# Cached attention: one sequence's turned keys kept together, its scores as eight 512-column products

## The chip, the cores and the metric

The kernel runs on one core of a Trainium2 chip, as one launch. The metric is the device time of that launch in microseconds (us). The median of three runs before the change is 1607.65 us (1607.25 to 1613.51).

## The reference

The reference is one inference step of a two-layer decoder on 512 prompt tokens and 8 sampled sequences of 8 tokens each, in float32. Each layer projects its tokens once, and four groups of heads work on the columns of the projection: a gated chunk MLP (A), retention (B), mLSTM (C) and forgetting attention (D). Their outputs are normalised, merged and projected by `w_out`; a residual and a norm follow, then a mixture of experts.

The change touches group D for the sampled sequences only. Each of them attends to 2,048 cached positions, whose keys, values and log forget gates lie in pages:

```python
def fox_sample(q, k, v, logf, k_past, v_past, lf_past):
    t = q.shape[1]
    suffix = (lax.cumsum(lf_past, axis=1, reverse=True) - lf_past).transpose(0, 2, 1)
    cn = jnp.cumsum(logf, axis=1).transpose(0, 2, 1)
    lp = jnp.einsum('bqhd,bkhd->bhqk', q, k_past) * scale + cn[..., :, None] + suffix[..., None, :]
    ln = jnp.einsum('bqhd,bkhd->bhqk', q, k) * scale + cn[..., :, None] - cn[..., None, :]
    ln = jnp.where(jnp.tril(jnp.ones((t, t), dtype=bool)), ln, -jnp.inf)
    p = jax.nn.softmax(jnp.concatenate([lp, ln], -1), -1)
    return (jnp.einsum('bhqk,bkhd->bqhd', p[..., :n_past], v_past)
            + jnp.einsum('bhqk,bkhd->bqhd', p[..., n_past:], v))
```

There are 4 heads of 64 columns, so the queries of one sequence are 32 rows (4 heads x 8 tokens).

## The kernel before, in words

Each engine has its own instruction list, written out by hand, and the lists meet in counted semaphores. A layer first makes the projection `z` (line 2091 holds most of its products), then the attention stage, then the output projection (lines 2459 and 2463), a router and the experts.

The attention stage weaves four things into each other: retention over five token tiles (`B_STEPS`), mLSTM over the same tiles (`C_STEPS`), prompt attention in 16 blocks (`D_STEPS`), and, between their parts, the steps of cached attention. `cache_steps(n)` takes the next n of 72 steps (`CACHE_STEPS`), at the same places in the lists of TensorE, ScalarE and VectorE. So the order is fixed, and only the waits between the engines set the time. Some products without use (`keep_busy`, line 1979) are put where TensorE would wait.

Step u belongs to sequence i = u // 8 with g = u % 8, and at the same time to the softmax of sequence j = i - 1:

- Keys. GpSimd gathers a sequence's keys in two halves into `kbuf` (line 879) as soon as the transposes of the half before are done, and its values into `vbuf` (line 873). TensorE turns four 128x128 blocks into PSUM bank 0 (line 2235) and signals `e_kps`; ScalarE copies them into `kTs` (`e_ksb`). `kTs` are two slots of 512 columns in `ring`, used in turn.
- Scores. In the next step TensorE multiplies that slot by the sequence's masked queries `qz` (line 2198): four products of 128 columns, one for each 32-row strip of bank 1, and signals `e_row`. The two pairs of heads add up in turn, so eight steps give a strip 512 columns.
- Softmax of sequence j. At g = 0 ScalarE copies bank 1 (`copy_scores`, `e_rsb`) and TensorE makes the scores of the new keys (line 2244). At g = 1 TensorE turns the copied scores (line 2208) and VectorE adds the forget terms `sfx` and takes the maximum (line 1527); g = 2 to 5 spread the maximum over the partitions (lines 2250 and 2256), at g = 6 ScalarE takes the Exp, and at g = 7 TensorE multiplies by the values (line 2217: 16 products of 256 columns in the four strips in turn) and adds up the weights (line 2222).

A float32 product is two instructions (passes) on TensorE, a transpose is one. A cache step's four transposes take as their place in the softmax the block k = 4 r + a of the key rows: turned row block a of step r stands in strip a, columns of r.

SyncE (SP) issues the loads. At the stage's start it loads the sampled states, then the five tiles of `x`, the layer's token rows (line 763: from the inputs in layer 0, from `kept` in layer 1). It then waits for retention and mLSTM to end, stores their states (lines 767, 771 and 772), loads the first half of `w_out` after the last key transposes (line 780), the norm's parameters after the last prompt block (line 777) and the second half of `w_out` after the last values (line 785). `x` is next read by the residual (line 1782), after the first output product. While the projection ran, `x` held row sums (`row_sum`); between that and the reload nothing else uses it.

Of the kernel before, what the change touches and what calls it, by code (L numbers as in the profile page):

```python
# [10 lines left out]
ACT = mybir.ActivationFunctionType  # L11
# [3 lines left out]
P = 128  # L15
# [3 lines left out]
DEC_BATCH = 8  # L19
# [5 lines left out]
HEADS = 4  # L25
HD = 64
GW = HEADS * HD
# [10 lines left out]
NP = NT - 1  # L38
# [17 lines left out]
KPP = PAST_LEN // P  # L56
# [13 lines left out]
SLAB = 512  # L70
# [31 lines left out]
def summed(pair, name):  # L102
# [18 lines left out]
    "c_t": 5, "c_mt": 5, "c_gin": 5, "c_kd": 5, "c_sw": 5, "c_cd": 5, "d_dg": 4, "d_ncr": 4, "d_lgx": 16, "d_y": 4,  # L121
    "rms_s": 3, "merged": 3, "m_sb": 10, "y_free": 5, "o_var": 5, "ln_n": 5, "r_lg": 1, "r_e2": 1, "r_picked": 3,
    "planned": 2, "n_mean": 5, "n_done": 5, "xT_ps": 20, "z_ps": N_UNITS[0], "ws_ps": 2, "gate_ps": 1, "a_ps": 1, "d_cum": 1,
    "e_T": 1, "e_cumps": 1, "b_T": 5, "e_kps": 64, "b_sc": 5, "e_row": 64, "b_out": 5, "b_up": 4, "e_psum": 8,
    "e_s": 8, "e_mt": 8, "e_bc": 8, "qm_ps": 2, "km_used": 8, "e_pv": 8, "c_T": 5, "c_row": 5, "c_sc": 5, "c_last": 5,
    "c_out": 5, "c_up": 5, "d_T": 4, "d_row": 4, "d_lg": 16, "d_pT": 16, "d_o": 16, "m_ps": 10, "e_fin": 1, "o_ps": 5,
    "r_ps": 5, "r_pos_ps": 3,
# [116 lines left out]
def decoder(nc, d):  # L244

    ctx = ExitStack()
    with ctx:
# [20 lines left out]
        x = sb("x", [P, NT, D_MODEL])  # L268
# [22 lines left out]
        kept = nc.dram_tensor("kept", (TOK, D_MODEL), F32, kind="Internal").ap()  # L291
        expert_rows = nc.dram_tensor("expert_rows", (AREA, D_MODEL), F32, kind="Internal").ap()

        ps = ctx.enter_context(nc.psum_tensor("ps", [P, 8, SLAB], F32))
# [20 lines left out]
        def carve(tensor, start, *dims):  # L315

            n = int(np.prod(dims))
            v = tensor[:, start:start + n]
            if len(dims) == 2:
                v = v.rearrange("p (a b) -> p a b", b=dims[1])  # L320
            if len(dims) == 3:
                v = v.rearrange("p (a b c) -> p a b c", b=dims[1], c=dims[2])
            return v
# [33 lines left out]
        HQ = HEADS * DEC_SEQ  # L357
        r01 = ring[:, 0:2, :].rearrange("p s c -> p (s c)")
        xs = [carve(r01, i * NK * HQ, NK, HQ) for i in range(2)]
        pp = [carve(r01, (2 + i) * NK * HQ, NK, HQ) for i in range(2)]  # L360
        kTs = [carve(r01, 2176 + i * SLAB, SLAB) for i in range(2)]
        srow = [carve(r01, 3200 + i * SLAB, SLAB) for i in range(2)]
        qz = carve(r01, 4224, PAIRS, DEC_BATCH, HQ)
        newb = carve(r01, 4736, DEC_BATCH, HEADS, DEC_SEQ)
        kTn = carve(r01, 4992, PAIRS, NS)
        sfx = carve(r01, 5120, DEC_BATCH, KPP, HEADS)
        lfg = carve(r01, 5632, DEC_BATCH, KPP, HEADS)
# [55 lines left out]
        x_words = x[:, :, :].rearrange("p t c -> p (t c)")  # L423
# [17 lines left out]
        ln1 = ring[:, 2, 2 * D_MODEL:4 * D_MODEL]  # L441

        CACHE_STEPS = 8 * (DEC_BATCH + 1)

        B_STEPS, C_STEPS, D_STEPS = (1, 1, 1), (1, 1, 2, 1), (1, 1)
        MT, BC, NEW = 0, P, 420
        CU = HEADS * (HD + 1)
        rows = [P] * NP + [NS]
# [211 lines left out]
        def sync_layer(sp, layer):  # L660
# [89 lines left out]
            for b in range(DEC_BATCH):  # L750
                at = slice(b % 2 * HD, (b % 2 + 1) * HD)
                for st, to in (("state_ret", rs[at, b // 2, :, :]), ("state_mlstm_c", cs[at, b // 2, :, 0:HD])):
                    sp.dma_start(to, d[st][L, b].rearrange("o h d e -> d (o h) e")).then_inc(s_in, 16)
                sp.dma_start(cs[at, b // 2, :, HD:HD + 1].rearrange("p h o -> p (h o)"), d["state_mlstm_n"][L, b].rearrange("o h d -> d (o h)"),
                             allow_slow_non_contiguous=True).then_inc(s_in, 16)
            for t in tiles:
                if layer > 0:
                    row = kept[t * P:t * P + rows[t], :]
                elif t < NP:
                    row = d["x_prompt"].rearrange("o s n -> (o s) n")[t * P:(t + 1) * P, :]  # L760
                else:
                    row = d["x_sample"].rearrange("b s n -> (b s) n")
                sp.dma_start(x[0:rows[t], t, :], row).then_inc(s_x1, 16)
            sp.wait_ge(b_state, upto(b_state, NT))
            for b in range(DEC_BATCH):
                at = slice(b % 2 * HD, (b % 2 + 1) * HD)
# [11 lines left out]

            sp.wait_ge(e_kps, upto(e_kps, 8 * DEC_BATCH))
            sp.dma_start(w_out[0], w_out_l[:, :, 0:SLAB]).then_inc(wout_in, 16)  # L780
            sp.wait_ge(d_pT, upto(d_pT, NP * HEADS))
            load_ln(ln1[:, 0:D_MODEL], "ln1_g")
            load_ln(ln1[:, D_MODEL:], "ln1_b")
# [135 lines left out]
        def scalar_layer(act, layer, due, own):  # L919
# [6 lines left out]
            def f(out, in_, fn, **kw):  # L926
                return nc.scalar.activation(out, in_, fn, **kw)  # L927
# [50 lines left out]

            def copy_scores(j):

                act.wait_ge(e_row, upto(e_row, 8 * j + 8))
                if j >= 2:
                    act.wait_ge(e_s, upto(e_s, j - 1))
                f(srow[j % 2], ps[:, 1, :], ACT.Copy).then_inc(e_rsb, 1)

            def cache_step(u):

                i, g = u // 8, u % 8
                if i < DEC_BATCH:
                    act.wait_ge(e_kps, upto(e_kps, u + 1))  # L990
                    if u >= 2:
                        act.wait_ge(e_row, upto(e_row, u - 1))
                    f(kTs[u % 2], ps[:, 0, :], ACT.Copy).then_inc(e_ksb, 1)
                if g == 0 and i > 0:
                    copy_scores(i - 1)
                if g == 6 and i > 0:
                    act.wait_ge(e_xs, upto(e_xs, i))
                    if i > 2:
                        act.wait_ge(e_pv, upto(e_pv, i - 2))
                    f(pp[(i - 1) % 2], xs[(i - 1) % 2], ACT.Exp).then_inc(e_p, 1)  # L1000
# [210 lines left out]
        def vector_layer(dve, layer, due, own):  # L1211
# [3 lines left out]
            def link(ins, sem=None):  # L1215

                sem = sem or chain_v
                ins.then_inc(sem, 1)
                dve.wait_ge(sem, own(sem))

            def tt(out, a, b, op):
                return V.tensor_tensor(out, a, b, op)  # L1222
# [15 lines left out]
            def key_terms():  # L1238

                dve.wait_ge(e_cumps, upto(e_cumps, 1))  # L1240
                link(V.tensor_copy(sfx[:, :, KPP - 1, :], ps[:, 5, 0:DEC_BATCH * HEADS].rearrange("p (b h) -> p b h", h=HEADS)), e_cumsb)
                for k in range(KPP - 2, -1, -1):
                    link(tt(sfx[:, :, k, :], sfx[:, :, k + 1, :], lfg[:, :, k + 1, :], ALU.add))

            def add_bias(of, i):
                at, t = UNITS[of][i]
# [723 lines left out]
        def tensor_layer(pe, layer, due):  # L1970
# [217 lines left out]
            kv = kbuf[:, :].rearrange("p (k c) -> p k c", k=KPP)  # L2188
            vv = vbuf[:, :].rearrange("p (k c) -> p k c", k=KPP)

            def cache_scores(u):

                r, pair, j = u // 2 % 4, u % 2, u // 8
                pe.wait_ge(e_ksb, upto(e_ksb, u + 1))
                if u % 8 == 0 and j >= 1:
                    pe.wait_ge(e_rsb, upto(e_rsb, j))
                for a in range(4):
                    m = mm(ps[a * HQ:(a + 1) * HQ, 1, r * P:(r + 1) * P], qz[:, pair, j, :], kTs[u % 2][:, a * P:(a + 1) * P],  # L2198
                           start=(pair == 0), stop=(pair == 1))
                m.then_inc(e_row, 1)  # L2200

            def turn_scores(j):
# [8 lines left out]
            def cache_values(j):  # L2211

                pe.wait_ge(v_in, upto(v_in, 16 * (j + 1)))
                pe.wait_ge(e_p, upto(e_p, j + 1))
                for k in range(KPP):
                    a = k % 4
                    mm(ps[a * HQ:(a + 1) * HQ, 3, 0:GW], pp[j % 2][:, k, :], vv[:, k, :], start=(k < 4), stop=(k >= KPP - 4 and a > 0))
                c = COLS["d_v"]
                mm(ps[0:HQ, 3, 0:GW], pp[j % 2][0:NS, KPP, :], zt[0:NS, NP, c:c + GW], start=False, stop=True)
                pe.wait_ge(e_lf, upto(e_lf, j + 1))  # L2220
                for a in range(4):
                    m = mm(ps[a * HQ:(a + 1) * HQ, 3, GW:GW + 1], ptot, T("ones")[:, 0:1], start=True, stop=True)
                m.then_inc(e_pv, 1)

            def cache_step(u):
# [3 lines left out]
                if i < DEC_BATCH:  # L2229
# [4 lines left out]
                    for a in range(4):  # L2234
                        m = tr(ps[:, 0, a * P:(a + 1) * P], kv[:, g // 2 * 4 + a, g % 2 * P:(g % 2 + 1) * P], idn)  # L2235
                    m.then_inc(e_kps, 1)
                if u >= 1 and u <= 8 * DEC_BATCH:
                    cache_scores(u - 1)
                if j >= 0 and g == 0:
                    if j > 0:  # L2240
                        pe.wait_ge(e_xs, upto(e_xs, j))
# [416 lines left out]
```

## Time and profile before

| | before |
|---|---|
| median of three runs | 1607.65 us |
| span of the profiled execution | 1596.3 us |
| its own time, taken as its span and the 11.4 us that the median has more | 1607.7 us |
| TensorE (PE) busy | 1420.5 us, 89% |
| VectorE (DVE) busy | 752.8 us, 47% |
| ScalarE (ACT) busy | 315.0 us, 20% |
| GpSimd (POOL) busy | 132.5 us, 8% |
| attention stage, layer 0 | about 206 to 470 us |
| attention stage, layer 1 | about 984 to 1246 us |

Times within the profile are microseconds from the span's start. PEld is the loading of weights into TensorE, which runs beside its products. A row of the timeline gives start, length, engine, line, operation, operands, count, and in square brackets how long the engine was idle before it and what ended that, where it was long enough to show. The chain that ended last is followed back from the last instruction; a piece of it is the time that the chain spends there. PEclk is the granted TensorE clock as a share of 2.4 GHz.

### The profile page before, as it was taken

How to read it: one execution, taken by the hardware profiler on the slowest of the kernel's cores; microseconds unless marked ns; L12 is line 12 of the kernel's file. 1: busy time of each engine (PE TensorE's matmuls, PEld its weight loads, DVE VectorE, ACT ScalarE, POOL GpSimd, SP SyncE). 2: the span in 40 equal slices, each digit the busy share in tenths (PEclk: the TensorE clock that was granted, in tenths of full speed). 3: DMA queues.
4: the chain of work that ended last, by engine and by line, in shares of the span. 5: the costliest groups of instructions: out<-in, count | busy, mean ns of one | idle time of the engine just before them, and what ended most of it. 6: DMA issues, size and time to landing. Idle time of an engine off the chain costs nothing.

```text
span 1596.3 us, 20123 instructions
## 1 busy us (share of the span) xinstructions
PE 1420.5 (89%) x7652; PEld 797.8 (50%) x7652; DVE 752.8 (47%) x1550; ACT 315.0 (20%) x653; POOL 132.5 (8%) x118
## 2 busy tenths in 40 slices
PE   8999988888989879999599999878989996999980
PEld 6454455555554535544246554645656444445540
DVE  4586544765674431111526764467468525111116
ACT  1010022332320111211211001333334001211112
POOL 0000200100000050000200020000100002300002
PEclk9999988899979879999799999989998996999995
DMA  9319663357542349999702322543883305799985
GB/s 298 106 35 285 212 192 121 133 144 167 156 174 61 132 157 384 405 409 392 265 20 108 106 88 82 183 171 117 144 162 132 108 1 237 270 405 405 411 323 178
DMA packets 138448, 314.48 MB, mean 197 GB/s; under 512 B 52100, under 2 KB 83844, under 8 KB 117252
## 3 DMA queue, kind: packets, MB, share of 16 engines
q1 hardware_dynamic: 110384, 195.30, 34.7%
q0 software_dynamic: 12672, 86.51, 17.9%
q10 hardware_dynamic: 15316, 31.62, 5.5%
q8 instruction: 51, 0.84, 0.2%
q14 instruction: 25, 0.20, 0.0%
HBM read 266.05 MB, written 47.35 MB: 196 GB/s over the span
## 4 chain that ended last, share of the span: by engine, by line
PE 64%; DVE 14%; issue 14%; DMA 4%; ACT 2%; POOL 1%; ACTq 0%; POOLq 0%; DVEq 0%; SPq 0%
PE ps L2091 15%; PE ps L2459 7%; PE ps L2131 6%; PE ps L2527 4%; DVE ring L1222 3%; PE ps L2235 3%; PE ps L2074 2%; DVE z L1222 2%; DMA kbuf<-in_cache_k,idx_k 2%; PE ps L1979 2%; PE ps L2534 2%; PE ps L2564 2%; PE ps L2198 2%; PE ps L2164 1%; PE ps L1990 1%
## 5 line engine op out<-in xcount | busy, mean ns | idle before, releaser
L1222 DVE TENSOR_TENSOR z<-z,ps 128x512 f32<-128x512 f32 (+1 forms) x118 | 68.3, 600 | 290.1 <-ACT z L927 208.2
L2091 PE MATMUL ps<-ring,x 128*128 128x512 f32 x400 | 177.1, 600 | 0.0
L927 ACT ACTIVATE ring<-ps 128x512 f32<-128x512 f32 (+2 forms) x186 | 96.0, 539 | 345.5 <-PE ps L2235 171.8
L2527 PE MATMUL ps<-ring,z 128*128 128x512 f32 x304 | 140.3, 616 | 1.7 <-ACT z L927 1.6
L927 ACT ACTIVATE z<-ps 128x512 f32<-128x512 f32 (+3 forms) x137 | 71.6, 535 | 343.8 <-PE ps L2527 129.9
L2091 PEld LDWEIGHTS ps<-ring,x 128*128 128x128 f32 x400 | 75.7, 191 | 93.1 <-issue 92.7
L2235 PE MATMUL ps<-tab,kbuf 128*128 128x128 f32 x512 | 87.2, 297 | 10.6 <-ACT ring L927 4.5
L2527 PEld LDWEIGHTS ps<-ring,z 128*128 128x128 f32 x304 | 58.0, 196 | 70.2 <-issue 69.2
L879 POOL DMA_INDIRECT kbuf<-in_cache_k,idx_k x32 | 33.1, 1035 | 648.2 <-DVE small L1455 327.0
L2235 PEld LDWEIGHTS ps<-tab,kbuf 128*128 128x128 f32 x512 | 62.4, 151 | 24.4 <-issue 9.7
L2131 PE MATMUL ps<-ring,xT 128*128 128x512 f32 (+1 forms) x192 | 73.7, 543 | 0.8 <-ACT xT L927 0.8
L2091 PE MATMUL ps<-ring,xT 128*128 128x512 f32 x160 | 70.5, 593 | 0.0
L2534 PE MATMUL ps<-ring,z 128*64 128x256 f32 x608 | 69.8, 382 | 0.1
L1222 DVE TENSOR_TENSOR z<-ps,vbuf 128x512 f32<-128x512 f32 (+3 forms) x64 | 34.0, 532 | 73.8 <-PE ps L2131 38.8
L2564 PE MATMUL ps<-ring,z 128*128 128x512 f32 x152 | 68.6, 594 | 0.0
L927 ACT ACTIVATE xT<-ps 128x512 f32<-128x512 f32 (+3 forms) x88 | 38.7, 474 | 150.0 <-PE ps L1990 144.7
L1222 DVE TENSOR_TENSOR ring<-ps,ring 128x512 f32<-128x512 f32 (+5 forms) x84 | 38.6, 477 | 56.3 <-PE ps L2373 32.8
L1222 DVE TENSOR_TENSOR ring<-ring 128x32 f32<-128x32 f32 (+1 forms) x55 | 62.9, 1145 | 1.4
L2459 PE MATMUL ps<-kbuf,xT 128*128 128x512 f32 x128 | 60.2, 626 | 3.0 <-DVE xT L1222 3.0
L1979 PE MATMUL ps<-tab 128*128 128x512 f32 x84 | 50.7, 714 | 8.5 <-DVE small L1534 8.5
L2198 PE MATMUL ps<-ring 128*32 128x128 f32 x1024 | 57.3, 298 | 0.0
L2459 PE MATMUL ps<-ring,xT 128*128 128x512 f32 x128 | 56.2, 592 | 0.0
(278 smaller groups left out, 2022.0 us busy)
## 6 DMA issues: line engine op xcount, KB each, us to landing
ring<-in_w SPq DMA_DIRECT2D x114, 1024.0 KB, 9.6
ring<-in_w_in SPq DMA_DIRECT2D x16, 1024.0 KB, 5.9
expert_rows<-zero SPq DMA_DIRECT2D x1, 13056.0 KB, 54.1
expert_rows<-z ACTq DMA_DIRECT2D x19, 512.0 KB, 7.9
z<-expert_rows ACTq DMA_DIRECT2D x17, 512.0 KB, 10.9
ring<-in_w_in SPq DMA_DIRECT2D x4, 2048.0 KB, 13.7
z<-expert_rows ACTq DMA_DIRECT2D x19, 256.0 KB, 8.8
expert_rows<-z ACTq DMA_DIRECT2D x38, 128.0 KB, 6.0
```

The costliest lines, as they stand in the source:

```text
L879: pool.indirect_dma_start(kbuf[:, half * w:(half + 1) * w], None, ck, bass.IndirectOffsetOnAxis(idx_k[:, half, b:b + 1], 0)).then_inc(k_in ...
L927: return nc.scalar.activation(out, in_, fn, **kw)
L1222: return V.tensor_tensor(out, a, b, op)
L1979: mm(ps[:, bank, :], idn, T("dec"), start=True, stop=True)
L2091: m = mm(ps[:, bank, :], turned[:, k, :], part[:, k, :], start=(k == 0), stop=(k == QK - 1))
L2131: m = mm(ps[0:n, i % 4, 0:w], xTv[:, k, t * P:t * P + n], weights[:, k, :], start=(k == 0), stop=(k == KD - 1))
L2198: m = mm(ps[a * HQ:(a + 1) * HQ, 1, r * P:(r + 1) * P], qz[:, pair, j, :], kTs[u % 2][:, a * P:(a + 1) * P], start=(pair == 0), stop=(pair ...
L2235: m = tr(ps[:, 0, a * P:(a + 1) * P], kv[:, g // 2 * 4 + a, g % 2 * P:(g % 2 + 1) * P], idn)
L2459: m = mm(ps[0:n, bank + hf, :], xTv[:, k, t * P:t * P + n], w_out[hf][:, k, :], start=(k == 0), stop=(k == KD - 1))
L2527: m = mm(ps[:, 2, :].rearrange("p (w f) -> p w f", w=2), xgT[0][:, q, :], w13[0][:, :, q, :], start=(q == 0), stop=(q == KD - 1))
L2534: m = mm(ps[w * HALF:(w + 1) * HALF, 3, 0:2 * BLOCK], xgT_half[:, q, :], w13[1][:, w, q, :], start=(q == 0), stop=(q == KD - 1))
L2564: m = mm(ps[:, 4 + hf, :], hT[0][:, c, :], w2[0][:, c, hf * SLAB:(hf + 1) * SLAB], start=(c == 0), stop=(c == 1))
```

## The change

All turned keys of a sequence stay until the last of them is there: `kTs` become ten slots of 512 columns in `x`, eight for the sequence and two more for the next one. In the first step of the next sequence (g = 0) TensorE makes the scores at once: eight products of 512 columns, for each pair of heads one per strip. A strip now stands for a slot pair, not for a block of a slot, so the places of the keys in the softmax are permuted (`k_place`) for the forget terms and for the values. `e_row` counts sequences, not steps. ScalarE waits for it before it copies a sequence's scores, and before it writes a slot that was used before. The reload of `x` moves behind the last scores in SP's list.

```diff
--- before.py
+++ after.py
@@ -121,7 +121,7 @@
     "c_t": 5, "c_mt": 5, "c_gin": 5, "c_kd": 5, "c_sw": 5, "c_cd": 5, "d_dg": 4, "d_ncr": 4, "d_lgx": 16, "d_y": 4,
-    "e_T": 1, "e_cumps": 1, "b_T": 5, "e_kps": 64, "b_sc": 5, "e_row": 64, "b_out": 5, "b_up": 4, "e_psum": 8,
+    "e_T": 1, "e_cumps": 1, "b_T": 5, "e_kps": 64, "b_sc": 5, "e_row": 8, "b_out": 5, "b_up": 4, "e_psum": 8,
@@ -358,7 +358,6 @@
         r01 = ring[:, 0:2, :].rearrange("p s c -> p (s c)")
         xs = [carve(r01, i * NK * HQ, NK, HQ) for i in range(2)]
         pp = [carve(r01, (2 + i) * NK * HQ, NK, HQ) for i in range(2)]
-        kTs = [carve(r01, 2176 + i * SLAB, SLAB) for i in range(2)]
         srow = [carve(r01, 3200 + i * SLAB, SLAB) for i in range(2)]
         qz = carve(r01, 4224, PAIRS, DEC_BATCH, HQ)
         newb = carve(r01, 4736, DEC_BATCH, HEADS, DEC_SEQ)
@@ -441,6 +440,13 @@
         ln1 = ring[:, 2, 2 * D_MODEL:4 * D_MODEL]
 
         CACHE_STEPS = 8 * (DEC_BATCH + 1)
+
+        K_SLOTS = 10
+        kTs = [carve(x_words, i * SLAB, SLAB) for i in range(K_SLOTS)]
+
+        def k_place(k):
+
+            return k % 4 * 4 + k // 4
 
         B_STEPS, C_STEPS, D_STEPS = (1, 1, 1), (1, 1, 2, 1), (1, 1)
         MT, BC, NEW = 0, P, 420
@@ -753,14 +759,6 @@
                     sp.dma_start(to, d[st][L, b].rearrange("o h d e -> d (o h) e")).then_inc(s_in, 16)
                 sp.dma_start(cs[at, b // 2, :, HD:HD + 1].rearrange("p h o -> p (h o)"), d["state_mlstm_n"][L, b].rearrange("o h d -> d (o h)"),
                              allow_slow_non_contiguous=True).then_inc(s_in, 16)
-            for t in tiles:
-                if layer > 0:
-                    row = kept[t * P:t * P + rows[t], :]
-                elif t < NP:
-                    row = d["x_prompt"].rearrange("o s n -> (o s) n")[t * P:(t + 1) * P, :]
-                else:
-                    row = d["x_sample"].rearrange("b s n -> (b s) n")
-                sp.dma_start(x[0:rows[t], t, :], row).then_inc(s_x1, 16)
             sp.wait_ge(b_state, upto(b_state, NT))
             for b in range(DEC_BATCH):
                 at = slice(b % 2 * HD, (b % 2 + 1) * HD)
@@ -778,6 +776,15 @@
 
             sp.wait_ge(e_kps, upto(e_kps, 8 * DEC_BATCH))
             sp.dma_start(w_out[0], w_out_l[:, :, 0:SLAB]).then_inc(wout_in, 16)
+            sp.wait_ge(e_row, upto(e_row, DEC_BATCH))
+            for t in tiles:
+                if layer > 0:
+                    row = kept[t * P:t * P + rows[t], :]
+                elif t < NP:
+                    row = d["x_prompt"].rearrange("o s n -> (o s) n")[t * P:(t + 1) * P, :]
+                else:
+                    row = d["x_sample"].rearrange("b s n -> (b s) n")
+                sp.dma_start(x[0:rows[t], t, :], row).then_inc(s_x1, 16)
             sp.wait_ge(d_pT, upto(d_pT, NP * HEADS))
             load_ln(ln1[:, 0:D_MODEL], "ln1_g")
             load_ln(ln1[:, D_MODEL:], "ln1_b")
@@ -978,7 +985,7 @@
 
             def copy_scores(j):
 
-                act.wait_ge(e_row, upto(e_row, 8 * j + 8))
+                act.wait_ge(e_row, upto(e_row, j + 1))
                 if j >= 2:
                     act.wait_ge(e_s, upto(e_s, j - 1))
                 f(srow[j % 2], ps[:, 1, :], ACT.Copy).then_inc(e_rsb, 1)
@@ -988,9 +995,9 @@
                 i, g = u // 8, u % 8
                 if i < DEC_BATCH:
                     act.wait_ge(e_kps, upto(e_kps, u + 1))
-                    if u >= 2:
-                        act.wait_ge(e_row, upto(e_row, u - 1))
-                    f(kTs[u % 2], ps[:, 0, :], ACT.Copy).then_inc(e_ksb, 1)
+                    if u >= K_SLOTS:
+                        act.wait_ge(e_row, upto(e_row, (u - K_SLOTS) // 8 + 1))
+                    f(kTs[u % K_SLOTS], ps[:, 0, :], ACT.Copy).then_inc(e_ksb, 1)
                 if g == 0 and i > 0:
                     copy_scores(i - 1)
                 if g == 6 and i > 0:
@@ -1238,9 +1245,9 @@
             def key_terms():
 
                 dve.wait_ge(e_cumps, upto(e_cumps, 1))
-                link(V.tensor_copy(sfx[:, :, KPP - 1, :], ps[:, 5, 0:DEC_BATCH * HEADS].rearrange("p (b h) -> p b h", h=HEADS)), e_cumsb)
+                link(V.tensor_copy(sfx[:, :, k_place(KPP - 1), :], ps[:, 5, 0:DEC_BATCH * HEADS].rearrange("p (b h) -> p b h", h=HEADS)), e_cumsb)
                 for k in range(KPP - 2, -1, -1):
-                    link(tt(sfx[:, :, k, :], sfx[:, :, k + 1, :], lfg[:, :, k + 1, :], ALU.add))
+                    link(tt(sfx[:, :, k_place(k), :], sfx[:, :, k_place(k + 1), :], lfg[:, :, k + 1, :], ALU.add))
 
             def add_bias(of, i):
                 at, t = UNITS[of][i]
@@ -2188,15 +2195,15 @@
             kv = kbuf[:, :].rearrange("p (k c) -> p k c", k=KPP)
             vv = vbuf[:, :].rearrange("p (k c) -> p k c", k=KPP)
 
-            def cache_scores(u):
-
-                r, pair, j = u // 2 % 4, u % 2, u // 8
-                pe.wait_ge(e_ksb, upto(e_ksb, u + 1))
-                if u % 8 == 0 and j >= 1:
+            def cache_scores(j):
+
+                pe.wait_ge(e_ksb, upto(e_ksb, 8 * (j + 1)))
+                if j >= 1:
                     pe.wait_ge(e_rsb, upto(e_rsb, j))
-                for a in range(4):
-                    m = mm(ps[a * HQ:(a + 1) * HQ, 1, r * P:(r + 1) * P], qz[:, pair, j, :], kTs[u % 2][:, a * P:(a + 1) * P],
-                           start=(pair == 0), stop=(pair == 1))
+                for pair in range(2):
+                    for r in range(4):
+                        m = mm(ps[r * HQ:(r + 1) * HQ, 1, :], qz[:, pair, j, :], kTs[(8 * j + 2 * r + pair) % K_SLOTS],
+                               start=(pair == 0), stop=(pair == 1))
                 m.then_inc(e_row, 1)
 
             def turn_scores(j):
@@ -2214,7 +2221,7 @@
                 pe.wait_ge(e_p, upto(e_p, j + 1))
                 for k in range(KPP):
                     a = k % 4
-                    mm(ps[a * HQ:(a + 1) * HQ, 3, 0:GW], pp[j % 2][:, k, :], vv[:, k, :], start=(k < 4), stop=(k >= KPP - 4 and a > 0))
+                    mm(ps[a * HQ:(a + 1) * HQ, 3, 0:GW], pp[j % 2][:, k_place(k), :], vv[:, k, :], start=(k < 4), stop=(k >= KPP - 4 and a > 0))
                 c = COLS["d_v"]
                 mm(ps[0:HQ, 3, 0:GW], pp[j % 2][0:NS, KPP, :], zt[0:NS, NP, c:c + GW], start=False, stop=True)
                 pe.wait_ge(e_lf, upto(e_lf, j + 1))
@@ -2234,8 +2241,8 @@
                     for a in range(4):
                         m = tr(ps[:, 0, a * P:(a + 1) * P], kv[:, g // 2 * 4 + a, g % 2 * P:(g % 2 + 1) * P], idn)
                     m.then_inc(e_kps, 1)
-                if u >= 1 and u <= 8 * DEC_BATCH:
-                    cache_scores(u - 1)
+                if j >= 0 and g == 0:
+                    cache_scores(j)
                 if j >= 0 and g == 0:
                     if j > 0:
                         pe.wait_ge(e_xs, upto(e_xs, j))
```

## Rows read from the trace of the kernel before

**Rows 1.** The page's chain that ended last: share of the span by engine.

```profile
PE 64%; DVE 14%; issue 14%; DMA 4%; ACT 2%; POOL 1%; ACTq 0%; POOLq 0%; DVEq 0%; SPq 0%
```

**Rows 2.** Chain by line, 206 to 470 us, then 984 to 1246 us.

```profile
by line: DVE ring L1222 9.2%; PE ps L2235 7.4%; PE ps L1979 5.6%; DMA kbuf<-in_cache_k,idx_k 5.6%; issue 4.8%; PE ps L2198 4.5%; PE ps L2164 4.3%; DVE xT L1222 3.9%; PE ps L2382 3.3%; DVE small L1527 3.3%; PE ps L2181 2.8%; PE ps L2217 2.7%
...
by line: DVE ring L1222 9.0%; PE ps L2235 7.8%; DMA kbuf<-in_cache_k,idx_k 6.0%; PE ps L1979 5.5%; PE ps L2198 4.8%; issue 4.2%; PE ps L2164 4.0%; PE ps L2217 3.8%; PE ps L2382 3.7%; DVE small L1527 3.3%; DVE xT L1222 3.1%; PE ps L2181 2.8%
```

**Rows 3.** Chain in time (start, us, what): first and last bursts of both layers.

```profile
210.53 0.36 PE ps L2198 x8
...
437.23 0.36 PE ps L2198 x8
...
988.40 0.36 PE ps L2198 x8
...
1212.12 0.36 PE ps L2198 x8
```

**Rows 4.** Timeline, PE: a step's transposes and burst; turned scores with transposes behind.

```profile
420.93 0.60 PE L2235 MATMUL ps<-tab,kbuf 128*128 128x128 f32 x4
421.45 0.43 PE L2198 MATMUL ps<-ring 128*32 128x128 f32 x8
...
265.72 0.66 PE L2208 MATMUL ps<-tab,ring 128*128 128x128 f32 x4
266.21 0.60 PE L2235 MATMUL ps<-tab,kbuf 128*128 128x128 f32 x4
```

**Rows 5.** Chain in time: value products, two-strip output products, projection products.

```profile
432.36 1.73 PE ps L2217 x32
...
488.57 7.09 PE ps L2463 x32
...
199.49 6.96 PE ps L2091 x16
```

**Rows 6.** Timeline, DVE and PE: retention's first tile, around its burst.

```profile
210.05 0.69 DVE L1222 TENSOR_TENSOR ring<-ps,tab 128x512 f32<-128x512 f32 x1 [0.75 <-PE ps L2148]
...
210.81 1.10 PE L2164 MATMUL ps<-z,ring 128*128 128x64 f32 x8
```

**Rows 7.** Timeline, PE: L2331 after the first steps of sequences 2 and 4.

```profile
296.80 0.39 PE L2331 MATMUL ps<-small,tab 128*128 128x8 f32 x2 [0.59 <-DVE small L1607]
...
353.64 0.28 PE L2331 MATMUL ps<-small,tab 64*64 64x8 f32 x2 [0.71 <-DVE small L1607]
```

**Rows 8.** Timeline, ACT: the copy of the last sequence's scores.

```profile
438.93 0.59 ACT L927 ACTIVATE ring<-ps 128x512 f32<-128x512 f32 x1
```

**Rows 9.** Chain in time: the longest piece of the stage, layer 0.

```profile
391.25 14.70 DMA kbuf<-in_cache_k,idx_k
```

**Rows 10.** SP's w_out load, the residual, the x loads' landing, one window.

```profile
432.04 0.39 SPq L780 DMA_DIRECT2D kbuf<-in_w_out  x1
...
488.43 1.21 DVE L1782 SCALAR_TENSOR_TENSOR x<-x,ps 128x1024 f32<-128x1024 f32 x1
...
DMA to landing us min/median/max: 3.6/8.1/9.8
...
440.00:450.00 10.00, 7.69 (x40) 5.30 (x39) 9.52 (x23) 3.22 (x7) 0.00 (x0) 0.85 0.36 154
```

**Rows 11.** Timeline and windows (PE PEld DVE ACT POOL, PEclk, DMA): both stages' starts.

```profile
208.31 0.60 PE L2235 MATMUL ps<-tab,kbuf 128*128 128x128 f32 x4
...
225.05 1.13 PE L2148 MATMUL ps<-ring 64*128 64x128 f32 x8 [1.51 <-ACT ring L927]
...
231.70 1.06 PE L2235 MATMUL ps<-tab,kbuf 128*128 128x128 f32 x4
...
986.19 0.60 PE L2235 MATMUL ps<-tab,kbuf 128*128 128x128 f32 x4
...
1006.68 0.60 PE L2235 MATMUL ps<-tab,kbuf 128*128 128x128 f32 x4
...
222.00:236.00 14.00, 12.40 (x89) 9.60 (x89) 3.29 (x9) 6.19 (x11) 0.93 (x1) 0.63 0.71 243
...
984.00:1008.00 24.00, 19.79 (x203) 14.45 (x202) 10.57 (x25) 9.55 (x18) 2.82 (x3) 1.00 0.74 195
```

## The prediction

> **What bounds the kernel now.** I read the page first, for the share of the engines in the chain that ended last: TensorE (PE) holds 64% of it and VectorE (DVE) 14% [rows 1]. Then I took the chain for the two stretches in which cached attention runs (206 to 470 us in layer 0, 984 to 1246 us in layer 1) [rows 2]. There no line has a tenth: DVE additions 9%, key transposes (L2235) 7 to 8%, score bursts (L2198) 4.5 and 4.8%. So the stage is not bound by PE; it is a relay in which PE, DVE and ScalarE (ACT) release each other, and what an edit is worth depends on who is waited for at its place. Then the chain piece by piece: of 64 bursts per layer 29 lie on it in layer 0, together 11.8 us, and 31 in layer 1, together 12.5 us [rows 3]. The others stand where PE waits for somebody afterwards. Last the timeline of all engines around these pieces, which tells how far behind the second-latest releaser is.
>
> **One burst before.** With the array at its full clock, 2.4 GHz, a cache step is four transposes and the eight score instructions of the step before (four products, two passes each). The burst starts 0.52 us after the transposes [rows 4] and holds the chain for 0.36 us before the next work [rows 3]. Does taking it away return more than its 0.36? Four transposes with transposes of the same form behind them take 0.49 [rows 4], against 0.52 here: at most 0.03 more each, which I leave out.
>
> **One burst after.** Eight products are 16 instructions of 512 columns, in the four 32-row strips in turn. The trace has no such burst, but it has its neighbour: the value products (L2217), also 128*32 with four strips in turn, are 32 instructions of 256 columns, the same 8,192 columns, in 1.73 us [rows 5]. The bounds: 1.73 us below, as the stream would have to be faster than any row for less; above, the 512-column products over two 64-wide strips (L2463), 32 in 7.09 us [rows 5], so 3.55 us for 16; the whole array's products, 6.96 us for 16 [rows 5], are no bound, since L2463 takes half of that at the same 512 columns. I take 1.73: four strips, as in L2217. So a burst costs 1.73 - 0.36 = 1.37 us more where it stands, and seven bursts per sequence are gone.
>
> The Trainium skill ("TensorE: Matmul & The Clock Gate", Part 3, measured speedup) gives 3.07 times for four tiles at 512 columns, where L2217 shows 6.96/1.73 = 4.0 times for equal columns. By that a burst would last 6.96/3.07 = 2.27 us, an estimate from that page, and the sum below would be 16 x 0.54 = 8.6 us worse.
>
> **What is removed, term by term.** A piece on the chain returns only what the next-latest releaser leaves. Layer 0: 6 of the 29 pieces are first steps of a sequence, which stay; the other 23 hold 9.2 us. In six the second releaser is close: in the first step DVE's product with the decay ends at 210.74 and the work behind the burst starts at 210.81 [rows 6], so 0.03 of 0.36 is left. The same pattern at 218.18, at 282.68 and 284.37 (mLSTM gates from DVE), and at 364.94 and 370.28 (masked keys from DVE) brings the six losses to 1.6 us. Removed: 7.6 us. Layer 1, in the same way: 5 of 31 stay, 26 hold 10.5 us, seven lose 1.9 us: 8.6 us. Together 16.2 us.
>
> **What is added.** Sixteen first steps get 1.37 us more. Eleven lie on the chain (layer 0: sequences 0, 1, 3, 5, 6, 7; layer 1: 1, 3, 5, 6, 7) and pay in full: 15.1. Sequence 0 of layer 1 stands just off the chain and pays nearly in full: 1.2. Sequences 2 and 4 stand ahead of products with the `last` table (L2331) before which PE is idle 0.59 and 0.71 us in layer 0 [rows 7], much the same in layer 1; after the step's own later savings they pay some 0.5 and 0.55: 2.1 for both layers. Together 18.4 us. Net: 18.4 - 16.2 = 2.2 us longer.
>
> **The waits.** ACT now waits for the whole burst before it copies a sequence's scores, some 1.4 us later. The turning of the scores one step later still finds them: between lie the new keys' product, other products and four transposes, at least 1.4 us, against 0.59 for the copy [rows 8]. Behind the waiting copy ACT has at worst the Exp of mLSTM's weights in sequence 2, and DVE has reductions and the sums of that sequence to do before it asks for them. The copies of the turned keys wait for a burst only when they write a slot again, two steps after that burst was issued; the old wait, a step after, was never the last. The permuted places of the suffix sums and the exponentials change no shape of an operation, so they cost nothing. The longest single wait of the chain, 14.7 us for a key gather [rows 9], moves with the transposes that request it and stays as long.
>
> **The move of x.** Five loads on SP's queue leave the start of the stage and come after the first half of w_out. Nobody waits for them early; the key gathers that they ran beside were not waited for either. Now they are issued some 8 us after w_out (432.04 us [rows 10]) and are needed at 488.43 by the residual [rows 10]. They took 3.6 to 9.8 us to land [rows 10], and the DMA engines are only 36% busy from 440 to 450 [rows 10]. Queued behind their wait on SP are the norm's parameters and w_out's second half, whose own later waits end after it. The cover is some 40 us; if it were gone, the residual would wait up to 9.8 us per layer. I cost it at nothing.
>
> **The sum.** The span was 1596.3 us; the median of the runs shown is 1607.65, so 11.4 us lie around the span and are taken as unchanged. 1607.65 + 2.2 = 1609.9 us.
>
> **Rivals.**
> *No change that can be told (forecast), 1603 to 1616 us, chance 0.60.* The mechanism above; the ends are errors of a third in either sum.
> *PE's time counts in full: faster, 1589 us, 0.13.* Bursts were 16 x 8 x 0.36 = 46 us and would be 16 x 1.73 = 28 us, so 18.4 us less, if PE were the limit at each place. For it speaks that PE has the largest share of the chain [rows 1]; against it that hardly half of the bursts lie on the chain, while the long burst stands ahead of work that is waited for in 11 of 16 places. It decides from some 10 us more returned than I count, that is if the first steps paid only half.
> *The strips overlap less at 512 columns: slower, 0.13.* At 3.55 us a burst it is 16 x 1.82 = 29 us more than the forecast, 1639 us; halfway, 1624. For it: two strips is all that the 512-column rows show. Against it: L2217, and that L2463 keeps its two strips full. The skill's 3.07 ("TensorE: Matmul & The Clock Gate", Part 3) would give 1618.5.
> *More time at the lower clock: slower, 1616 to 1621 us, 0.10.* In layer 0 PE idled 1.51 us behind ACT up to 225.05 us, and the granted clock is 0.63 from 222 to 236 us, mostly the level of 1.2 GHz [rows 11]; in layer 1 the same work ran on at 2.4 GHz (granted clock 1.00 from 984 to 1008 us [rows 11]). From the first key transposes to those of sequence 1's start it took 23.4 against 20.5 us [rows 11]: 2.9 us for one such stretch. Without the small bursts PE idles longer wherever it waits, so more stretches may fall; three more take it past 0.5%. Against it: the keep-busy products stay.
> *The x loads come late, 0.02*, up to 1625 us. Other causes: 0.02.
>
> **Numbers.** From no change, 0.5% is 8.0 us: faster is below 1599.6, slower above 1615.7; about what a measurement here can tell from no change. Faster takes the second case: 0.13. Slower takes the third, the fourth and the x loads, and little of the rest: 0.26. Within: 0.61. The range 1597 to 1625 leaves out most of the faster case and the far half of the overlap case.
>
> **What would show it.** Line 2198 with 256 instructions, each about 0.6 us by its record, and bursts of 1.7 us start to start; if 2.3 or 3.5, the third case. The stages should be 0 to 3 us longer each, L2331's idle time before sequences 2 and 4 gone, the gap of the residual unchanged. Were the stage shorter by 5 us or more, the small bursts cost more than their 0.36 us, or the long one was covered. The clock in 40 slices tells the fourth case.

## The result, and the profile after

The change made the kernel slower by about 1%. Median 1621.7 us of four executions (1612.1 to 1629.9) against 1607.5 us, ratio 1.0098, 95% interval [1.0052, 1.0143]; on a second chip, beside other experiments, 1.0103 [1.0060, 1.0146]. The ratios here and below leave out executions more than 1.5% above the fastest of their kernel, among them four of twelve of the quarter burst below (1623 to 1634 us; with them its ratio of medians is 1.009). The time lies inside the range on record, but outside its likeliest case: the forecast was no change.

On the page of the changed kernel, TensorE's (PE) share of the chain that ended last rose from 64% [rows 1] to 67%.

Seven lines came in above the burst, so L2198 is now L2205, L2217 is L2224, L2331 is L2338, L2250 is L2257. The chain by line over 206 to 475 us and 988 to 1260 us, to be read against [rows 2]:

```profile
by line: DVE ring L1229 9.5%; PE ps L2224 7.6%; PE ps L2242 7.3%; PE ps L1986 6.8%; PE ps L2205 5.8%; issue 4.4%; PE ps L2171 4.4%; PE ps L2389 3.4%; DVE small L1534 3.2%; PE ps L2188 2.8%; DVE xT L1229 2.7%; PE ps L2180 2.7%; PE ps L2176 2
...
by line: DVE ring L1229 9.2%; PE ps L2242 7.2%; PE ps L2224 6.8%; PE ps L1986 6.4%; PE ps L2205 6.1%; DMA kbuf<-in_cache_k,idx_k 5.6%; PE ps L2171 4.3%; issue 4.1%; DVE small L1534 3.2%; PE ps L2188 2.7%; DVE xT L1229 2.7%; PE ps L2180 2.6%
```

The surprise is not the burst (L2205, 5.8 and 6.1%) but the value products, L2224, which the change left at the same columns: from 2.7 and 3.8% to 7.6 and 6.8%. In each layer five of the eight sequences' value products now take 2.30 to 3.48 us start to start, where before all but one took 1.84 to 1.86; and more of them lie on the chain (in layer 0 all eight, before the change four). They run at a lower clock. PE's timeline after the change:

```profile
298.19 1.92 PE L2205 MATMUL ps<-x,ring 128*32 128x512 f32 x16
300.04 0.42 PE L2251 MATMUL ps<-ring 128*64 128x32 f32 x4
...
301.96 0.29 PE L2338 MATMUL ps<-small,tab 128*128 128x8 f32 x2
...
318.20 0.60 PE L2338 MATMUL ps<-small,tab 128*128 128x8 f32 x2 [2.13 <-DVE small L1614]
318.64 1.09 PE L2242 MATMUL ps<-tab,kbuf 128*128 128x128 f32 x4
319.67 2.82 PE L2224 MATMUL ps<-vbuf,ring 128*32 128x256 f32 x32
...
339.44 0.39 PE L2338 MATMUL ps<-small,tab 128*128 128x8 f32 x2 [2.13 <-DVE small L1614]
```

and the same places before the change:

```profile
317.07 0.39 PE L2331 MATMUL ps<-small,tab 128*128 128x8 f32 x2 [1.11 <-DVE small L1607]
317.31 0.64 PE L2235 MATMUL ps<-tab,kbuf 128*128 128x128 f32 x4
...
318.12 1.91 PE L2217 MATMUL ps<-vbuf,ring 128*32 128x256 f32 x32
...
335.64 0.39 PE L2331 MATMUL ps<-small,tab 128*128 128x8 f32 x2 [1.31 <-DVE small L1607]
```

Read the brackets: without the small bursts PE comes to VectorE's (DVE) product 0.8 to 1.0 us earlier and idles that much longer, 2.13 us for 1.11 and 1.31. After the first of these waits the transposes take 1.09 us for 0.64 and the value products 2.82 for 1.91: the array (TensorE's grid of multipliers) has dropped from 2.4 to 1.2 GHz. The windows show how general that is. Each row is one layer's attention stage, from its first key transposes to the first output product; behind PE, PEld, DVE, ACT and POOL comes the granted clock. Before:

```profile
208.31:470.68 262.37, 228.02 (x1940) 149.30 (x1939) 159.81 (x381) 85.93 (x199) 20.38 (x22) 0.90 0.54 152
986.19:1245.54 259.35, 224.58 (x1941) 146.16 (x1939) 159.78 (x381) 85.70 (x199) 20.46 (x22) 0.91 0.57 154
```

After:

```profile
208.73:474.82 266.09, 225.71 (x1556) 146.29 (x1555) 159.64 (x381) 85.96 (x199) 21.21 (x22) 0.87 0.54 150
990.08:1260.18 270.10, 225.95 (x1556) 145.21 (x1555) 159.63 (x381) 86.06 (x199) 21.21 (x22) 0.87 0.52 148
```

The stages are 3.7 and 10.8 us longer, 14.5 together, and the span grew by 13.9 (1596.3 to 1610.2): all of the loss is in them. A granted clock of 0.90 means that 2 x (1 - 0.90) of the stretch ran at 1.2 GHz. Summed over windows of 1 us (finer than the two digits above), that **lower-clock time** of both stages is 99.0 us before and 136.5 us after, in 11 stretches before and 25 after (the expectations below, from rougher sums, say 101 and 138). In layer 1, where the first 24 us had run at 1.00 [rows 11], the same work now falls to 0.79:

```profile
1000.00:1016.00 16.00, 13.00 (x89) 9.30 (x89) 4.96 (x13) 5.83 (x10) 0.94 (x1) 0.79 0.54 159
```

### The profile page after: what moved, and what is told of

Same layout as the page of the kernel before. It is cut to its first block, busy times and chain, and to the rows that moved or that the text cites. A ratio compares the mean times of both kernels' runs of the same rounds, so it can differ in the third digit from the quotient of the medians.

```text
span 1610.2 us, 18571 instructions
## 1 busy us (share of the span) xinstructions
PE 1418.6 (88%) x6884; PEld 792.0 (49%) x6884; DVE 752.3 (47%) x1550; ACT 315.3 (20%) x653; POOL 133.7 (8%) x118
## 3 DMA queue, kind: packets, MB, share of 16 engines
q0 software_dynamic: 12672, 86.51, 17.3%
## 4 chain that ended last, share of the span: by engine, by line
PE 67%; DVE 14%; issue 14%; ACT 2%; DMA 2%; POOL 1%; ACTq 0%; POOLq 0%; DVEq 0%; SPq 0%
PE ps L2098 15%; PE ps L2466 7%; PE ps L2138 5%; PE ps L2534 4%; DVE ring L1229 3%; PE ps L2242 2%; PE ps L2224 2%; PE ps L1986 2%; PE ps L2081 2%; DVE z L1229 2%; PE ps L2541 2%; PE ps L2205 2%; PE ps L2571 2%; PE ps L2171 1%; PE ps L1997 1%
## 5 line engine op out<-in xcount | busy, mean ns | idle before, releaser
L934 ACT ACTIVATE x<-ps 128x512 f32<-128x512 f32 x128 | 75.9, 593 | 179.7 <-PE ps L2242 179.6
L934 ACT ACTIVATE ring<-ps 128x256 f32<-128x256 f32 (+2 forms) x58 | 22.3, 421 | 184.5 <-PE ps L2019 157.1
```

## The experiments

Two theories. **Clock**: the small bursts kept PE active between its waits; without them the array drops to 1.2 GHz more often. **Price**: sixteen long bursts cost more on the path than the small ones did, and the clock is a bystander. A third, **move**: the late x loads or the slots' waits.

For all runs, in us: the ratio to before, timed on the same chip, with its interval; the two stages of the profiled execution together; their lower-clock time. The last column is explained below the table.

| kernel | ratio | stages | lower clock | rest |
|---|---|---|---|---|
| before | 1 | 521.7 | 99.0 | 0 |
| after | 1.0098 [1.0052, 1.0143] | 536.2 | 136.5 | -0.5 |
| after, again | 1.0103 [1.0060, 1.0146] | 545.9 | 153.6 | +2.4 |
| slots only | 0.9992 [0.9962, 1.0022] | 523.6 | 105.8 | -0.8 |
| spare bursts | 1.0049 [1.0017, 1.0081] | 540.4 | 99.0 | +18.7 |
| quarter burst | 1.0053 [1.0018, 1.0088] | 539.9 | 187.7 | -17.3 |
| half bursts | 1.0156 [1.0115, 1.0197] | 541.4 | 136.5 | +4.7 |
| half filled after | 1.0055 [1.0029, 1.0080] | 534.7 | 99.0 | +13.0 |
| filled after | 1.0038 [1.0009, 1.0066] | 523.1 | 61.4 | +16.4 |
| filled before | 0.9987 [0.9962, 1.0013] | 530.5 | 105.8 | +6.1 |
| placed after | 0.9916 [0.9886, 0.9946] | 508.0 | 37.5 | +10.9 |
| placed before | 0.9848 [0.9812, 0.9885] | 499.5 | 20.5 | +9.2 |

What does 1 us at the lower clock cost? Executions of one kernel tell it, since they run the same instructions. Of 26 executions of before on one chip, the time and the mean granted clock go together with a correlation of -0.89 and 12.5 us per 0.01 of clock; of 12 of the spare-burst kernel, -0.93 and 14.0. In a span of 1597 us, 0.01 of clock is 32 us at 1.2 GHz: so 12.5 / 32 to 14.0 / 32, about 0.4 us for each. It is an estimate: twelve executions each of slots only, filled after and filled before give 13.2 to 14.1, but half filled after 7.2 at a correlation of only -0.35, and six of after, again 16.8. "Rest" is the change of the stages against before less 0.4 times the change of the lower-clock time: what the kernel would have gained or lost at an unchanged clock, by this estimate. Worked out from the mean time and the mean clock of whole executions of each kernel instead of from one profile ("by the means" below), the rest is +2.8 for after, again, -1.0 for slots only, +18.1 for spare bursts, -13.0 for the quarter burst, +7.4 for half bursts, and +10.2, +17.8, +6.4, +14.2 and +10.3 for the filled and placed kernels in the table's order: within 4.3 us of the table everywhere. The Trainium skill ("TensorE: Matmul & The Clock Gate", "HAM oscillation — how this bites in real kernels") takes half of the throttled time as the penalty. The executions here, with 0.4, agree roughly, a little below; that PE waits anyway in part of that time may be why, but no run separates it.

**Slots only.** The kernel before with ten slots and the late x loads, everything else as it was.

```diff
-                    if u >= 2:
-                        act.wait_ge(e_row, upto(e_row, u - 1))
-                    f(kTs[u % 2], ps[:, 0, :], ACT.Copy).then_inc(e_ksb, 1)
+                    if u >= K_SLOTS:
+                        act.wait_ge(e_row, upto(e_row, u - K_SLOTS + 1))
+                    f(kTs[u % K_SLOTS], ps[:, 0, :], ACT.Copy).then_inc(e_ksb, 1)
...
+            sp.wait_ge(e_row, upto(e_row, 8 * DEC_BATCH))
+            for t in tiles:
```

> The kernel before, with only the places changed: ten key slots in the token rows' buffer in place of two, ScalarE's copies waiting for a slot ten steps back, and the token rows loaded again after the last burst; the 64 small bursts, the score layout and all steps as before. Move theory (the late loads or the slots' waits cost the time): slower than before by 10 us or more. Clock and price theories: as before within 0.4%, 1602 to 1613 us, with about 101 us at the lower clock in the two stages.

Measured 0.9992: the move theory falls.

**Spare bursts.** After, with the removed activity put back and nothing done with it.

```diff
+            def spare_burst(u):
+                pe.wait_ge(e_ksb, upto(e_ksb, u + 1))
+                for a in range(4):
+                    mm(ps[a * HQ:(a + 1) * HQ, 1, 0:P], qz[:, u % 2, max(u // 8 - 1, 0), :], kTs[u % K_SLOTS][:, a * P:(a + 1) * P], start=True, stop=True)
...
+                if i < DEC_BATCH and g >= 1:
+                    spare_burst(u - 1)
```

> The changed kernel, with spare products added: in seven of a sequence's eight steps TensorE again issues a burst of four 128-column products on the slot just filled, into the score bank after it has been read; nothing uses them. Clock theory (the small bursts kept TensorE active between its waits, and without them the granted clock falls more often): the time at the lower level in the two attention stages falls from the changed kernel's 138 us to about the 101 us of before, which gives back about 15 us; the 112 spare bursts cost the 7/8 of 16.2 us that I worked out for the small ones, 14 us; so 1610 to 1624 us, not slower than the changed kernel. Price theory (the 16 long bursts cost more than the small ones did, the clock being a bystander): the lower-clock time stays near 138 us and the 14 us come on top: about 1636 us.

Measured 1.0049 [1.0017, 1.0081], with 112 bursts more. The interval overlaps the changed kernel's, so that it is faster is not shown by this run alone; that it is not slower speaks against the price theory, whose 1636 us would be 1.018 of the 1607.5 known then. Lower-clock time 99.0 us, back at before's (the 16.2 us had counted only these seven steps, so the 14 was set too low):

```profile
208.41:477.03 268.62, 236.28 (x2004) 148.26 (x2003) 159.97 (x381) 86.14 (x199) 20.47 (x22) 0.92 0.52 149
990.38:1262.17 271.79, 240.99 (x2004) 151.67 (x2003) 159.80 (x381) 86.18 (x199) 20.60 (x22) 0.90 0.50 147
```

As its clock is before's, this kernel also prices the sixteen long bursts in place of sixteen small ones alone: +18.7 us in the stages.

**Quarter burst.** After, with three quarters of each long burst left out.

```diff
-mm(ps[r * HQ:(r + 1) * HQ, 1, :], ..., kTs[(8 * j + 2 * r + pair) % K_SLOTS],
+mm(ps[r * HQ:(r + 1) * HQ, 1, 0:P], ..., kTs[(8 * j + 2 * r + pair) % K_SLOTS][:, 0:P],
```

> The changed kernel, with each product of a long burst cut from 512 columns to the first 128: three quarters of the cached keys' scores are not computed. Price theory: a burst falls from 1.85 to about 0.5 us, and with 11 to 16 of them on the path the time falls by 15 to 22 us, to 1600 to 1607 us; lower-clock time unchanged near 138 us or less. Clock theory: the path is shortened by the same 15 to 22 us, but TensorE has still less to do, so the lower-clock time in the two stages stays at 138 us or grows, and a part of the gain is lost: 1605 to 1615 us, and still not faster than before although it does a quarter of the score work.

Measured 1.0053: with a quarter of the score work it is still slower than before. Its burst is short (0.64 us by the record), and against the changed kernel the path did give up 16.8 us at an unchanged clock (15.8 by the means), within the 15 to 22 that both theories had; but the lower-clock time grew by another 51.2 us, to 187.7. One stretch after a 4.20 us wait for a key gather ran low for nearly all of 42 us, though PE was busy for 40 of them (windows, columns as above):

```profile
404.00:446.00 42.00, 40.00 (x173) 26.86 (x173) 18.96 (x44) 12.32 (x31) 0.00 (x0) 0.51 0.30 93
```

Price alone had it at before's time or under it (1600 to 1607 us against the 1607.5 known then) with no more lower-clock time, and misses both. Less work made the clock worse.

**Half bursts.** Two bursts of eight 256-column products for each sequence, in the old layout.

```diff
-                if u >= 1 and u <= 8 * DEC_BATCH:
-                    cache_scores(u - 1)
+                if u >= 4 and u <= 8 * DEC_BATCH and u % 4 == 0:
+                    cache_scores(u - 4)
```

> Eight slots and two bursts of eight 256-column products for each sequence, after its fourth and its eighth key slab, in the old score layout: between the two kernels in size and number. Price theory: each costs about 0.95 us; the first of a sequence falls into a step that has waits and is partly hidden, so 8 to 15 us less than the changed kernel's bursts on the path: 1607 to 1614 us. Clock theory: the lower-clock time lies between 101 and 138 us and the time between the two kernels in step with it: about 1 us for each 2.5 us of lower-clock time over 101 us.

Measured 1.0156, above both expectations. The clock did not come halfway back: 136.5 us, as in the changed kernel. Nor was the first half hidden: in layer 0 the halves hold 6.4% of the chain, where the long burst held 5.8%. What it loses beyond the changed kernel is thus not the clock's but the bursts' price, a rest of +4.7 (+7.4 by the means). Why two places of activity return nothing of the clock where seven return all is open.

**After again, filled after, half filled after.** The fill is unused 128-column products ahead of PE's waits, while the score bank is free:

```diff
+            def fill(times):
+                u = taken[0] - 1
+                if u >= 8 and u % 8 == 0:
+                    return
+                for _ in range(times):
+                    mm(ps[:, 1, 0:SLAB // 4], idn, T("dec")[:, 0:SLAB // 4], start=True, stop=True)
...
                if j >= 0 and g == 2:
+                    fill(5)
                    pe.wait_ge(e_pm, upto(e_pm, j + 1))
...
+                fill(5)
                pe.wait_ge(c_mt, upto(c_mt, t + 1))
```

> The changed kernel unaltered, to have it beside the next ones on one chip: slower than before by the 0.5 to 1.4% measured already, with the spare-burst run's 0.5% at the lower end; no theory expects otherwise. If it comes out within 0.5% of before, the change costs nothing that can be measured and both theories explain too much.

> The changed kernel with more work: ahead of five waits of TensorE in the cached stage (the maximum's, the shifted scores', the memory mixer's m, the two carried states') it issues 4 to 8 unused 128-column products into the score bank while that is free, up to about 45 us of TensorE time in the two stages, of which the waits can hide 20 to 30 us. Clock theory: the lower-clock time of the two stages falls from 138 us to 70 or less, which at about 0.45 us each gives back 30 us, against 15 to 20 us of fill that is not hidden: faster than the changed kernel by 5 to 20 us, and level with the kernel before or faster. Price theory: the fill that is not hidden comes on top, slower than the changed kernel by 10 us or more.

> The changed kernel with about half the fill (2 products at each wait, 4 at the shifted scores'). Clock theory: lower-clock time between the changed kernel's 138 us and the fully filled one's, and time between them in step; nearly all of this dose fits into the waits, so at least 5 us faster than the changed kernel if the lower-clock time falls by 20 us. Price theory: no faster than the changed kernel.

On one chip: no fill 1.0103, half 1.0055, full 1.0038, with lower-clock times 153.6, 99.0 and 61.4 us. More work, less time, in step with the dose; only level with before, as I had hoped for the full fill, it is not. The price theory, by which the fill comes on top, falls. Of the full fill, 3.4 and 3.1% of the two stages' chain, 17 us, lay on the path, which is about its rest of +16.4.

**Filled before.** The same for the kernel before, where only repeats of finished bursts fit into the bank, at even steps:

```diff
+                v = u - 1
+                r, j = v // 2 % 4, v // 8
+                for pair in (0, 1) * (v % 2 * (times + 1) // 2):
+                    for a in range(4):
+                        mm(ps[a * HQ:(a + 1) * HQ, 1, r * P:(r + 1) * P], qz[:, pair, j, :], kTs[(v - v % 2 + pair) % K_SLOTS][:, a * P:(a + 1) * P],
+                           start=(pair == 0), stop=(pair == 1))
```

> The kernel before with its ten-slot places (which alone changed nothing) and repeats of the last finished small bursts at the same five waits, fewer of them, and only at even steps, where the bank allows it. Clock theory: lower-clock time falls from about 100 us to 60 to 80 us, gives back 9 to 18 us against some 5 to 10 us of repeats that are not hidden: as before or up to 10 us faster. Price theory: slower than before by 5 to 10 us.

Measured 0.9987, as before; the profiled execution's lower-clock time, 105.8 us, is not below before's. That execution was the slowest of twelve; by their mean clock, 0.929 against 0.925, all twelve spent some 15 us less at 1.2 GHz than before, and the 6 us or so which that returns are used up by its rest. The profiled timeline shows that the fill missed the longest wait, still whole:

```profile
268.59 1.20 PE L1982 MATMUL ps<-tab 128*128 128x512 f32 x1 [4.26 <-DVE small L1537]
```

**Placed after, placed before.** So the fill was put by the traces: at that wait (it belongs to the steps g = 2 and 3), at the other idle places, and nowhere that the filled kernel's chain had run through it.

```diff
                elif j >= 0 and g in (2, 3):
+                    fill(14)
                    pe.wait_ge(e_dg, upto(e_dg, j + 1))
...
+                if t > 0:
+                    fill(4)
                pe.wait_ge(c_mt, upto(c_mt, t + 1))
...
+                if taken[0] > 8 * DEC_BATCH + 1:
+                    fill(4)
                pe.wait_ge(d_pTsb, upto(d_pTsb, m_ + 1))
```

> The changed kernel with the fill put only where the traces show TensorE idle (14 products ahead of the 4.26 us wait for the running maximum, 4 to 5 at the maximum's turn, at the memory mixer's m from its second tile on, at two tiles' carried state, at one tile's turned keys, and at the late value products), and none where the chain of the filled kernel ran through it (17 us of its two stages). Clock theory: lower-clock time stays at 60 to 90 us and about 10 us of fill leaves the path: 5 to 15 us faster than the filled kernel's ratio of 1.0038, so 0.994 to 1.002 of before. Price theory: with less work than the filled kernel it would only go back toward the changed kernel's 1.010.

> The kernel before in the ten-slot places, with the same placing of repeats of its small bursts at even steps and the same few late products. If lower-clock time falls from about 100 to 60 to 80 us and the repeats stay hidden, 8 to 15 us faster than before (0.991 to 0.995), faster than both kernels. If the clock is no lever: as before within 0.3%, or slower by the repeats that are not hidden.

Measured 0.9916 and 0.9848, better than either expectation: both beat the kernel before, the second with 1575.0 us against 1596.1. Of the 8.5 us between their stages, 17.0 us of lower-clock time make 6.8. What the fill does is seen at the 4.26 us wait, here after the change, PE's timeline:

```profile
264.62 3.29 PE L2238 MATMUL ps<-tab 128*128 128x128 f32 x28
269.05 1.99 PE L1986 MATMUL ps<-tab 128*128 128x512 f32 x4 [1.14 <-DVE small L1541]
```

The products behind the wait take 1.99 us; before the change, after the unfilled wait, they took 3.71:

```profile
272.89 3.71 PE L1979 MATMUL ps<-tab 128*128 128x512 f32 x4 [4.26 <-DVE small L1534]
```

and the stages of the placed kernel with small bursts run almost wholly at 2.4 GHz:

```profile
207.46:455.85 248.39, 220.40 (x2256) 147.37 (x2255) 160.05 (x381) 85.41 (x199) 20.47 (x22) 0.99 0.56 161
969.34:1220.42 251.08, 223.64 (x2256) 149.15 (x2255) 160.02 (x381) 85.41 (x199) 20.46 (x22) 0.97 0.55 159
```

## Why the prediction missed

- **The burst after, 1.73 us:** 1.85 by 298.19 to 300.04, 0.12 more each. The neighbour was well chosen, its row was not: 1.73 is a short piece of the chain, while start to start the same value products took 1.84 (432.18 to 434.02). Four strips do overlap at 512 columns, so the third rival falls: 6.96 / 1.85 is 3.8 times [rows 5]. The Trainium skill ("TensorE: Matmul & The Clock Gate", Part 3, measured speedup) gives its 3.07 times for four strips of 32 rows. The strips here are of 32 columns, and the trace does not bear out the 2.27 us worked out from that figure.
- **What is added, 18.4 us:** close, though each burst was 0.12 longer. The spare-burst kernel has nearly the small bursts and before's lower-clock time, and pays 18.7 (18.1 by the means).
- **What is removed, 16.2 us:** right at one clock, wrong as a sum of time. Taking the 112 small bursts out again (spare bursts to after) shortened the profiled stages by only 4.2 us, while the lower-clock time rose by 37.5 us. At 0.4 each that is 15.0 us, and 4.2 + 15.0 = 19.2 us is what the removal would have returned. By the means (spare bursts to after, again, each against before on its chip) it even cost 9.8 us, with 62.6 us more at 1.2 GHz; at an unchanged clock it would have returned 15.3. **This is the step that failed**: each removed burst was credited at the clock of before. A burst off the chain was counted as free to remove, but it was what PE did between two waits.
- **The net, 2.2 us longer:** at an unchanged clock the two profiled executions of the change give -0.5 and +2.4. The 38 to 55 us more at 1.2 GHz, 15 to 22 us, are the loss.
- **The waits and the move of x:** right. Slots only changed nothing (0.9992); PE no longer idles before L2338 at 301.96, as forecast; the first residual follows the work ahead of it without a gap (492.57 us). The x loads take 7.0 to 11.0 us to land, a little longer than [rows 10], far from the 40 us of cover.
- **The rivals:** what came was *more time at the lower clock*, 1616 to 1621 us, held at one chance in ten; the 1621.7 measured lie at its upper end. The mechanism was named in full; the argument against it, that the keep-busy products stay, weighed too much. They stand at other waits: not at L2338, where the idle time grew to 2.13 us. Three more stretches were thought of; fourteen came, most of them shorter than the one priced.
- **PE's time in full** (faster, 1589 us) falls: the kernel became slower.
- **The range** to 1625 us holds the measured time by luck: its upper part was left for half of the overlap case, which did not come.
- **The 11.4 us around the span** are not there: the changed kernel's profiled execution of 1612.11 us has a span of 1610.2. The profiled execution of before was simply a quicker one than the median, as the spread by clock allows. The forecast, counted from the median, loses nothing by it.

That the granted clock causes the time, and does not only go with it, rests on the fills: they do no useful work, and the changed kernel with them is faster, in step with the lower-clock time. What exactly makes the array drop at one wait and not at another is open.

## What to carry to other kernels

Before taking work away from an engine that waits often, look at the granted clock of the stretch: work that is off the chain may be what holds it, and removing it can cost more than it returns. Price such an edit twice, once at the old clock and once with the waits longer, and count, if its executions show no other figure, the 0.4 us or so of this kernel for each us at 1.2 GHz. Where a trace shows an idle wait with slow products behind it, unused products placed in that wait, and only there, were worth 1.5% here on the kernel with small bursts, and made the one with long bursts 0.8% faster than before where it had been 1% slower.

## What the runs showed of the hardware

- Executions of the same kernel on the same chip differ by over 1% (before: 1588 to 1606 us in 26 counted executions), and the clock accounts for most of it (correlation -0.89).
- Idle time alone doesn't tell where the array falls: before the change it fell in layer 0 behind 1.51 us and ran on at 2.4 GHz through the same work of layer 1 [rows 11], behind the same 1.51 us:

```profile
1002.92 0.71 PE L2148 MATMUL ps<-ring 64*128 64x128 f32 x8 [1.51 <-ACT ring L927]
```

- Once low, it stayed low for nearly all of 42 us in which PE was busy for 40 (quarter burst).
- Of the 4.26 us wait, unused products left 1.14, and the four instructions behind it ran in 1.99 instead of 3.71 us.
